# Seven places instead of six for the expert tiles that are always loaded, two rooms instead of three for the further ones

**Profile.** How to read it: one execution, slowest core, us unless ns; L and a number is a source line. 1 busy time by engine, 2 the same in 40 slices (tenths; PEclk the granted TensorE clock), 3 DMA queues, 4 the chain that set the end, 5 groups by cost and what they waited for, 6 DMA issues and landing times.

```text
span 2304.1 us, 51223 instructions
## 1 busy us (share of the span) xinstructions
PE 2042.7 (89%) x21418; PEld 1605.7 (70%) x21418; DVE 1130.7 (49%) x1801; ACT 748.0 (32%) x1265; POOL 320.9 (14%) x377
## 2 busy tenths in 40 slices
PE   6999888879998989999679987887899988999995
PEld 4996578759998545555469955776699975555554
DVE  3474567746445422222273765776554472222225
ACT  4223455523323212221142244663423232222221
POOL 0000022200000323232100000222000013232320
PEclk8998889989998999999889997999999989999998
DMA  8335510003334599898653274000133428898987
GB/s 334 130 117 196 191 58 9 3 12 130 134 118 184 240 374 347 321 350 331 250 209 111 110 274 167 4 8 3 56 133 114 187 88 349 331 355 331 355 299 291
DMA packets 69419, 438.06 MB, mean 190 GB/s; under 512 B 23872, under 2 KB 26944, under 8 KB 37568
## 3 DMA queue, kind: packets, MB, share of 16 engines
q1 hardware_dynamic: 37648, 381.94, 43.3%
q0 software_dynamic: 28800, 37.83, 4.7%
q10 hardware_dynamic: 2736, 14.94, 1.6%
HBM read 546.03 MB, written 57.93 MB: 262 GB/s over the span
## 4 chain that ended last, share of the span: by engine, by line
PE 54%; DMA 19%; DVE 13%; ACT 4%; issue 4%; PEld 3%; POOL 1%; SPq 0%; PEldq 0%; DVEq 0%; POOLq 0%; ACTq 0%
PE ps L1525 38%; DMA arena<-h_rows,mat 9%; PE ps L2158 8%; DMA y_rows<-arena,mat 6%; PE ps L2181 4%; PEld ps L1525 3%; PE ps L2145 2%; DMA slot<-weights 2%; DVE arena L1196 2%; DMA arena<-y_rows 1%; DMA h_room<-weights 1%; DVE W_lo L466 1%; DVE arena L1182 1%; DVE X L1460 1%; ACT arena L664 1%
## 5 line engine op out<-in xcount | busy, mean ns | idle before, releaser
L1525 PE MATMUL ps<-arena 64*64 64x64 f32 (+7 forms) x8896 | 337.1, 242 | 56.2 <-issue 18.4
L1525 PEld LDWEIGHTS ps<-arena 64*64 64x64 f32 (+3 forms) x8896 | 295.9, 141 | 100.0 <-issue 61.4
L1525 PE MATMUL ps<-H_hi,W_lo 128*128 128x384 f32 x768 | 262.9, 342 | 23.1 <-DVE H_lo L992 18.8
L2158 PE MATMUL ps<-arena 128*64 128x256 f32 x1408 | 260.0, 385 | 7.2 <-DMA h_room<-weights 5.3
L1525 PE MATMUL ps<-H_lo,W_hi 128*128 128x384 f32 x768 | 261.4, 340 | 0.0
L1525 PE MATMUL ps<-H_hi,W_hi 128*128 128x384 f32 x768 | 261.2, 340 | 0.0
L466 DVE TENSOR_TENSOR W_lo<-slot,W_hi 128x3072 fp32r<-128x3072 f32 x53 | 178.0, 3359 | 139.5 <-ACT W_hi L460 139.1
L460 ACT ACTIVATE W_hi<-slot 128x3072 fp32r<-128x3072 f32 x53 | 147.0, 2774 | 245.6 <-PE ps L1525 194.6
L2158 PEld LDWEIGHTS ps<-arena 128*64 128x64 f32 x1408 | 150.9, 138 | 86.8 <-issue 18.4
L580 POOL TENSOR_TENSOR arena<-arena,con 128x256 f32<-128x256 f32 x144 | 92.9, 645 | 734.0 <-ACT arena L786 571.4
L2158 PE MATMUL ps<-h_room,arena 128*64 128x256 f32 x768 | 182.5, 392 | 0.0
(11 more groups left out here) (290 smaller groups left out, 3722.6 us busy)
## 6 DMA issues: line engine op xcount, KB each, us to landing
slot<-weights SPq DMA_DIRECT2D x130, 1536.0 KB, 7.7
arena<-weights SPq DMA_DIRECT2D x92, 1536.0 KB, 10.0
h_room<-weights ACTq DMA_DIRECT2D x48, 1536.0 KB
branches<-weights ACTq DMA_DIRECT2D x24, 1536.0 KB
arena<-y_rows SPq DMA_DIRECT2D x8, 1536.0 KB, 18.8
slot<-y_rows SPq DMA_DIRECT2D x4, 1536.0 KB, 8.1
mat<-params SPq DMA_DIRECT2D x3, 1664.0 KB, 18.4
h_room<-weights SPq DMA_DIRECT2D x2, 1536.0 KB, 28.7
```

The costliest lines, as they stand in the source:

```text
L1525: mm = eng.matmul(*args, **kw)
L2158: mm = eng.matmul(ps[o, 2 + i % 2, 0:256], XT[:, i % 2, k, o], w[h][0][:, k * 256:(k + 1) * 256], start=(k == 0), stop=(k == KD - 1))
```

**Starting point.**

| what | value |
|---|---|
| median of 3 runs | 2297.01 us |
| lowest, highest | 2292.53, 2320.36 us |
| the profiled execution's own time | 2305.87 us |
| its span in the profile | 2304.1 us |
| TensorE (PE) busy | 2042.7 us (89%) |
| VectorE (DVE), ScalarE (ACT), GpSimd (POOL) busy | 1130.7, 748.0, 320.9 us |
| HBM over the span | 262 GB/s |
| chain that ended last, by engine | PE 54%, DMA 19%, DVE 13% |

**Reference program.**

```python
def moe(h, P, l):                       # D_MODEL 1024, N_EXPERTS 64, TOP_K 6, D_EXPERT 128, D_SHARED 256
    hf = h.reshape(b * t, d)            # 384 tokens in all
    scores = jax.nn.sigmoid(jnp.dot(hf, P['router_w'][l]))
    _, idx = lax.top_k(scores + P['router_bias'][l], TOP_K)
    sel = jnp.take_along_axis(scores, idx, axis=-1)
    wts = sel / jnp.sum(sel, axis=-1, keepdims=True) * ROUTED_SCALE
    combine = jnp.sum(jax.nn.one_hot(idx, N_EXPERTS) * wts[..., None], axis=1)
    hid = jax.nn.silu(jnp.einsum('nd,edf->nef', hf, P['exp_gate'][l])) * jnp.einsum('nd,edf->nef', hf, P['exp_up'][l])
    routed = jnp.einsum('nef,efd->nd', hid * combine[..., None], P['exp_down'][l])
    shared = jnp.dot(jax.nn.silu(jnp.dot(hf, P['sh_gate'][l])) * jnp.dot(hf, P['sh_up'][l]), P['sh_down'][l])
    return routed + shared
```

**Modification.** The ring gets a seventh place in the first half of the tensor `h_room` (the half of H). That half was one of the three rooms; the two that stay are one in `branches` and one in the second half of `h_room`. The seventh tile is loaded under the same condition as those in the last two places of the old ring. The first room no longer needs its clearing by GpSimd, the counts of landings per place follow the new length, and a further tile now waits for the pair of the further tile two before it, where it was three before it.

```diff
-W_RING, X_RING = 6, 4
-assert len(STATIC) % W_RING == 0
+W_RING, X_RING = 7, 4
+def fills_of(r):
+    return len(range(r, len(STATIC), W_RING))
...
-        ring = [slot[0][:, :], slot[1][:, :]] + [at(PARTS + i * SLOT_W, SLOT_W) for i in range(4)]
-        more_w = [h_room[:, 0:SLOT_W], branches[:, 0:SLOT_W], h_room[:, SLOT_W:2 * SLOT_W]]
+        ring = [slot[0][:, :], slot[1][:, :]] + [at(PARTS + i * SLOT_W, SLOT_W) for i in range(4)] + [h_room[:, 0:SLOT_W]]
+        more_w = [branches[:, 0:SLOT_W], h_room[:, SLOT_W:2 * SLOT_W]]
         ROOMS = len(more_w)
...
                     elif i < W_RING:
-                        eng.wait_ge(parts_used, S_EXP - 1 + (i - SLOTS) // 2)
+                        eng.wait_ge(parts_used, S_EXP - 1 + min((i - SLOTS) // 2, 1))
...
                         do(eng.memset(ROWS_IN[0], 0.0), blank)
-                        do(eng.memset(more_w[0], 0.0), blank)
...
-                do(eng.memset(more_w[2], 0.0), blank)
+                do(eng.memset(more_w[1], 0.0), blank)
...
                 turned(0)
                 eng.wait_ge(more_ready, 1)
-                eng.wait_ge(blank, 2)
+                eng.wait_ge(room_blank, 1)
                 further(0)
-                eng.wait_ge(room_blank, 1)
-                further(1)
...
                         turned(1)
                         eng.wait_ge(blank, X_RING + ROOMS - 1)
-                        further(2)
+                        further(1)
...
-                do(eng.memset(more_w[1], 0.0), room_blank)
+                do(eng.memset(more_w[0], 0.0), room_blank)
...
-                            eng.wait_ge(ring_landed[2 * t + k // 3], 16 * (len(STATIC) // W_RING + 1))
+                            eng.wait_ge(ring_landed[2 * t + k // 3], 16 * (fills_of(2 * t + k // 3) + 1))
```

More of the change, by code:

```diff
@@ L2198, in rows_back @@
                     for x, rows_ in enumerate((RO[:, t, :], ring[2 * t + 1][:, 2 * D:3 * D], ring[2 * t + 1][:, 0:D])):
-                        eng.wait_ge(*((summed, 2 * t + 1), (ring_landed[2 * t + 1], 16 * (len(STATIC) // W_RING + 1)), (summed, 2 * t + 2))[x])
+                        eng.wait_ge(*((summed, 2 * t + 1), (ring_landed[2 * t + 1], 16 * (fills_of(2 * t + 1) + 1)), (summed, 2 * t + 2))[x])
                         for k in range(KD):
```

**Predicted.** TensorE was taken to set the time in the expert pairs. Layer 0 about +8 us, skipped issues some 4 us, less about 3 us for less traffic at the start: +9 us on 2297.01, so 2306 us, range 2295 to 2325 us.

**After the run.** Change in run time: +0.67%.

The change made the kernel slower, by less than one per cent. Over 20 runs of each the median is 2323.81 us after (2307.09 to 2338.81) and 2308.17 us before (2292.53 to 2320.36): ratio 1.0067, 95% interval 1.0046 to 1.0087, or about 15 us. The profiled execution of the changed kernel has a span of 2326.7 us at a mean granted clock of 0.939, against 2304.1 us at 0.946 before.

The account below looks back on a forecast made before the run.

Parts of the forecast that it names:

- No wait for the ring, so the seventh place gains nothing of its own.: Expert pairs: TensorE has no listed wait for a ring tile, so loading one tile earlier removes no wait of its own.
- The waits at pairs 4 and 5: Layer 0: 8 to 11 us of waiting before each of these pairs, less 5.3 us there now: about +14 us.
- The wait at pair 7: Layer 0: the fifth further tile, like the fourth, follows one pair later; no size given.
- What comes back: Layer 0: some 6 us return as gathers catch up during the waits and one load less competes at the start.
- the +8 us of the sum: Layer 0: about +14 us of waits before pairs 4 and 5, less some 6 us that come back.
- Skipped issues: Both layers: they gate about 13 pairs a layer, 0.1 to 0.3 us each if signalled at once, some 4 us altogether.
- a lighter start: Start with less traffic: gives back about 3 us.

**Why the prediction was right, and where it was off.**

The main cause: with two rooms (buffers for the further tiles) a further tile is issued when the pair of the further tile two before it is done, not three. Where the tile is real, that is, its expert exists and 1536 KB are loaded, that is too late for TensorE, which waits for weights at pairs 4, 5 and 7 of layer 0, for 12.5, 10.1 and 3.7 us. With three rooms and the ring of six kept, and only the issues moved later, skipped ones with them, the kernel took 2324.04 us against 2305.17 us (ratio 1.0087, 1.0057 to 1.0117). The full change has 1.0067 (1.0046 to 1.0087). With every real further tile left out, the changed kernel and the old one took 2284.38 and 2285.28 us (ratios to before 0.9911, 0.9879 to 0.9943, and 0.9909, 0.9876 to 0.9941).

- **The time.** 2306 us was predicted on a base of 2297.01 us, +9 us; the median of 20 runs rose by 15.6 us, from 2308.17 to 2323.81 us. Direction and main mechanism were right, the size was low. The 2323.81 us lie just under the upper bound of 2325 us, as the base, a median of three runs, lay 11 us under the median of 20.
- **"No wait for the ring, so the seventh place gains nothing of its own."** No gain showed. With nothing real to load in the rooms, seven places and two rooms were 0.9 us from six and three, though these intervals leave room for several us. With two rooms and the ring of six the ratio was 1.0101 (1.0061 to 1.0140), so the seventh place may return something beside the waits, but the interval does not show it apart from the change's.
- **The waits at pairs 4 and 5.** 8 to 11 us each were estimated, less the 5.3 us of before: +14 us. They measured 12.49 and 10.11 us. The estimate took something off the 12.4 us from issue to start that the trace of before had; but the third tile is issued into DMA engines that are as full as then (share 0.98 in 796:816 us, where before had 1.01), and took 12.7 us. The Trainium skill, "DMA: Bandwidth & Descriptors", section "Issuing engines are not separate DMA queues", says that DMAs of all issuing engines interleave on the same 16 DMA engines; the trace agrees: ScalarE's three tiles took 12.7, 10.2 and 10.4 us from issue to the waiting matmul, and tiles of the same size that SyncE issued between 770 and 900 us took 8.7 to 13.2 us to land (medians by target).
- **The wait at pair 7.** The prediction said that the fifth tile too follows later, but its sum gave it no term. It measured 3.74 us. With it the waits for the three real tiles are 26.3 us against 5.3 us, +21 us and not +14. This term of layer 0 was sized too low. The clock, down to 0.73 and 0.67 of 2.4 GHz in the windows of the waits, had no term either: the first matmul after these waits takes 0.66 us where one at full clock takes 0.40, and TensorE's busy time in the stretch of layer 0 rose by 2.2 us.
- **What comes back.** Some 6 us were expected in layer 0 from gathers (the loads of the token rows) that catch up and from one load less at the start. Waits for gathered rows fell by 8.4 us (13.1 to 4.7) and those of the down product for VectorE's copy by 4.4 us (5.5 to 1.1). These 12.8 us are more than forecast, and kept layer 0 at +11.1 us, near the +8 us of the sum: two terms were too small, and their errors of 7 us each way cancelled. That part is luck.
- **Skipped issues.** The prediction gave them 4 us in both layers if a skip signals at once. It does, 0.20 us after its issue. (The issue at 1938.92 us that the prediction took for the third tile's in layer 1 is the fourth's; the third, at 1914.22 us and 0.11 us long, is skipped as well, so nothing hangs on it.) The waits came in another form: three of 3.1 to 4.5 us in layer 1, where ScalarE stands in a wait for a scatter ahead of the issue, and none of note elsewhere. Moving the issue ahead of that wait took them from 11.4 to 0.3 us and the time stayed (ratio 1.0075, 1.0053 to 1.0096), as waits for gathered rows rose from 10.4 to 18.7 us. The waits for skipped issues are therefore not worth their length here, and what the 4 us term is worth is not shown apart from nothing.
- **Layer 1 stays partly open.** The sum had about nothing for it: its part of the 4 us for skips less its part of the 3 us for a lighter start. From the first to the last silu it is 339.13 us before and 344.71 us after, +5.6 us and the larger part of what the sum missed, and 343.3 to 344.8 us in every other run with the later issue and the real tiles; with those left out it is 336.79 (old kernel) and 334.22 us (changed). Each is one profile, and they do not agree on the form: in the changed kernel TensorE stands 4.9 us longer and is busy 0.7 us longer (320.04 to 320.75), with the later issue alone it is busy 5.5 us longer (325.50, granted clock 0.97 instead of 0.99). The second real tile is issued 5.2 us after the first where it was 1.3 us, but the later issue alone kept the 1.3 us and has 344.78 us. Why two real tiles should cost more with two rooms is not shown.
- **Between the layers.** The sum had no term, and the profile after is 8.7 us longer there (785.71 to 794.38 us). The three profiled kernels with seven places have 793.7 to 794.4 us, the four with six have 783.2 to 790.1 us. The cause is not shown, and the medians do not bear out a cost of the seventh place: with two rooms the kernel with six places took 2326.25 us, no less than the change.

**What to carry to other kernels.**

When two buffer pools share a fixed memory, look for the pool that the critical engine waits for at present: a place moved to the ring that was never waited for bought nothing that showed here, and the room it left cost waits of up to the full landing time of a load (12.5, 10.1 and 3.7 us for three real tiles). Count what lies between the moment a room is free again and the next use of that room: with two rooms the load for pair 4 was issued when pair 2 was down, right before pair 4 would have started, and 12.5 of the 12.7 us from issue to start were exposed; a third room puts one more pair between them, 6.5 us where nothing holds it. And a wait that a profile lists is worth its length only if the next resource is not as late: in layer 1 the gathered rows were, and took it over.

**What the runs showed of the hardware.**

- A DMA that is skipped by its condition still signals, and does so at once: issue at 1994.49 us, the waiting matmul at 1994.69 us.
- Loads cost more than the waits that bear their name. With the five real tiles of layer 0 skipped, the old kernel's expert stretch there fell by 17.3 us, though only one wait of 5.3 us bore their name. 16.9 of these us lie before the silu of pair 8 (68.70 and 51.75 us from the first silu). There TensorE also lost 4.1 us waiting for gathered rows and 2.4 us for VectorE's copies, none of which is listed with the tiles skipped, and was busy 56.06 us instead of 51.01 for the same 394 matmuls, at a granted clock of 0.93 instead of 1.00. An estimate by bytes comes out near: five tiles are 7.9 MB, or 18.5 us at the 424 GB/s of a full window (776:796 us before the change). That bytes alone set the price is not shown.

```profile
776.00:796.00 20.00, 17.00 (x128) 10.51 (x125) 3.86 (x8) 2.95 (x6) 8.28 (x7) 0.91 1.01 424
779.04:847.73 68.69, 56.06 (x394) 32.70 (x396) 15.42 (x32) 11.48 (x24) 17.41 (x18) 0.93 0.95 390
```

and the second stretch with the real tiles skipped:

```profile
769.33:821.10 51.77, 51.01 (x394) 30.37 (x396) 15.32 (x32) 11.81 (x25) 17.41 (x18) 1.00 0.92 355
```
